# Turning three unrolled head tiles into a loop, moving GpSimd pads and the key bias to VectorE, and moving one weight block

## The diff under test

On all engines the three tiles after the first become turns of a hardware loop. TensorE does the last block of a tile's first unit after the transposes of the second softmax instead of before them. The four memsets of padding move from GpSimd to VectorE, in the forget stage, and TensorE's wait for them goes. The bias rows of the keys, which VectorE made in one operation and ScalarE copied in four, are written by VectorE in four operations of half the partitions.

```diff
--- before.py
+++ after.py
@@ -257,7 +257,6 @@
         vec_done = sem("vec_done")
         act_done = sem("act_done")
         zeros_set = sem("zeros_set")
-        pads_set = sem("pads_set")
         h_set = sem("h_set")
         sq_set = sem("sq_set")
         acc_set = sem("acc_set")
@@ -349,23 +348,13 @@
         def _(pool):
 
             pool.memset(v_area[:].bitcast(F32), 0.0).then_inc(zeros_set, 1)
-            for layer in range(DEPTH):
-
-                pool.wait_ge(forget_mm, layer + 1)
-                pool.memset(q_rest(2, 0)[half(1), :].bitcast(F32), 0.0).then_inc(pads_set, 1)
-                pool.wait_ge(pads_set, 4 * layer + 1)
-                pool.memset(q_rest(2, 1)[half(0), :].bitcast(F32), 0.0).then_inc(pads_set, 1)
-                for n, part in enumerate((PT_HI, PT_LO)):
-                    pool.wait_ge(pads_set, 4 * layer + 2 + n)
-                    zeros = area[:, part + PT_OFF[-1] - P:part + PT_OFF[-1]]
-                    pool.memset(zeros.bitcast(F32), 0.0).then_inc(pads_set, 1)
 
 
         @block.tensor
         def _(pe):
             c = Counts(pe, [w_set, u_set, acc_set, rstd_set, up_set, g_set, h_set, wf_set, staged,
                             rows_set, qk_set, v_set, exp_set, prob_set, pt_set, o_sq, o_rstd, o_set,
-                            tail_read, m_set, pads_set])
+                            tail_read, m_set])
 
             def three(dst, hi, lo, x_hi, x_lo, start, stop, **kw):
 
@@ -522,8 +511,9 @@
                 pe.wait_ge(staged, c.next(staged, 2))
                 unit(0, 0, 3)
                 turn_values(0)
-                unit(0, 3)
+                unit(0, 3, 7)
                 turn_probs(1)
+                unit(0, 7)
                 unit(1, 0, 2)
                 weighted(1, 1, False, True)
                 pe.wait_ge(rows_set, c.next(rows_set, 2))
@@ -558,8 +548,6 @@
                 if before:
                     diff_norm()
                 pe.wait_ge(qk_set, c.next(qk_set, 2))
-                if not before:
-                    pe.wait_ge(pads_set, c.next(pads_set, 4))
                 stick_scores(0)
                 unit(3, 5)
                 pe.wait_ge(staged, c.next(staged))
@@ -597,7 +585,7 @@
 
             def mixer():
                 heads(False)
-                for _t in range(1, NT):
+                with c.turns(1, NT) as _t:
                     heads(True)
 
                 def gate(k, first_block=0, end=UNIT):
@@ -802,12 +790,6 @@
                 act.wait_ge(forget_in, c.next(forget_in))
                 hi(run_rounded, tile(4)).then_inc(forget_out, 1)
 
-            def key_bias():
-                act.wait_ge(forget_in, c.next(forget_in))
-                for branch in (1, 0):
-                    for hd in range(2):
-                        hi(k_bias(branch, hd)[half(1 - hd), :], tile(6)[half(1 - hd), :])
-
             def split_qk(branch, which, k):
                 split(k % SLOTS)
                 qk_hi(branch, which, k)
@@ -915,7 +897,6 @@
                     qk_hi(2, 2, 1)
                 else:
                     split_qk(2, 2, 1)
-                    key_bias()
                 c.skip(staged)
                 if before:
                     output_square()
@@ -954,7 +935,7 @@
             def mixer(layer, gain):
                 forget(layer)
                 heads(0, False)
-                for t in range(1, NT):
+                with c.turns(1, NT) as t:
                     heads(t, True)
                 rest_of_tile(NT, project=False)
                 output_square()
@@ -1101,6 +1082,11 @@
                 stage_qk(2, 0, 0)
                 y, soft, neg, run = tile(3), tile(2), tile(6), tile(4)
                 dve.wait_ge(forget_mm, c.next(forget_mm))
+                for part in (PT_HI, PT_LO):
+                    zeros = area[:, part + PT_OFF[-1] - P:part + PT_OFF[-1]]
+                    dve.memset(zeros.bitcast(F32), 0.0)
+                for hd in range(2):
+                    dve.memset(q_rest(2, hd)[half(1 - hd), :].bitcast(F32), 0.0)
                 dve.tensor_tensor(y, ps[:, AUX, :], rstd[:], ALU.mult).then_inc(vec_done, 1)
                 dve.wait_ge(vec_done, c.next(vec_done))
                 dve.tensor_scalar(y, y, par[:, bass.ds(layer + P_FB, 1)], None, ALU.add).then_inc(forget_in, 1)
@@ -1125,8 +1111,13 @@
                 stage(1, 1.0)
                 dve.scalar_tensor_tensor(neg, run_hi, mask(2), base_r[:], ALU.mult, ALU.add).then_inc(vec_done, 1)
                 dve.wait_ge(vec_done, c.next(vec_done))
-                dve.scalar_tensor_tensor(neg, soft, mask(3), neg, ALU.mult, ALU.add).then_inc(forget_in, 1)
-                c.skip(forget_in)
+                for branch in (1, 0):
+                    for hd in range(2):
+                        o = half(1 - hd)
+                        last = dve.scalar_tensor_tensor(k_bias(branch, hd)[o, :], soft[o, :], mask(3)[o, :],
+                                                        neg[o, :], ALU.mult, ALU.add)
+                last.then_inc(vec_done, 1)
+                dve.wait_ge(vec_done, c.next(vec_done))
 
             def stage(k, scale):
                 take(k, scale)
```

## The computation

```python
for l in range(DEPTH):                       # DEPTH = 2
    h = h + 0.5 * _swiglu(_rmsnorm(h, ffn1_norm[l]), ffn1_w1[l], ffn1_w3[l], ffn1_w2[l])
    u = _rmsnorm(h, mix_norm[l])
    z = u @ w_in[l]
    (a_q, a_k, a_v, b_q, b_k, b_v, b_f, c_q, c_k, c_v, g) = jnp.split(z, split_idx, axis=-1)
    o_a = _diff_attention(a_q, a_k, a_v, ...)              # 4 heads, two softmaxes subtracted
    o_b = _forgetting_attention(b_q, b_k, b_v, b_f, ...)   # 8 heads, bias from a running sum
    o_c = _stick_breaking_attention(c_q, c_k, c_v)         # 8 heads
    gates = jax.nn.sigmoid(g.reshape(b, s, N_BRANCH, D_MODEL))
    m = (gates[:, :, 0] * (o_a @ proj_a[l]) + gates[:, :, 1] * (o_b @ proj_b[l])
         + gates[:, :, 2] * (o_c @ proj_c[l]))
    h = h + m @ w_out[l]
    h = h + 0.5 * _swiglu(_rmsnorm(h, ffn2_norm[l]), ffn2_w1[l], ffn2_w3[l], ffn2_w2[l])
return _rmsnorm(h, final_norm)
```

## Where the time went without the edit

| | before |
|---|---|
| time, median of 3 runs (lowest, highest) | 2615.7 us (2615.27, 2617.48) |
| time of the profiled execution | 2615.27 us |
| span of the profiled execution | 2613.5 us |
| TensorE (PE) busy | 2579.9 us, 99% |
| VectorE (DVE) busy | 1429.5 us, 55% |
| ScalarE (ACT) busy | 1104.7 us, 42% |
| GpSimd (POOL) busy | 7.0 us |
| chain that ended last | PE 91%, DVE 4%, ACT 2%, issue 2% |
| mean granted TensorE clock | 0.998 |
| DMA | 91 GB/s over the span |

### Profiler output for the unedited kernel

One profiled execution on the slowest core, in us unless ns is written; L12 is line 12 of the kernel. 1 busy time (PEld: TensorE's weight loads), 2 busy tenths in 40 slices (PEclk: granted clock), 3 DMA queues, 4 the chain that ended last, 5 costly groups with the idle time before them and its releaser, 6 DMA issues.

```text
span 2613.5 us, 37200 instructions
## 1 busy us (share of the span) xinstructions
PE 2579.9 (99%) x11966; PEld 2142.6 (82%) x11966; DVE 1429.5 (55%) x2260; ACT 1104.7 (42%) x1856; POOL 7.0 (0%) x13
## 2 busy tenths in 40 slices
PE   7999999999999999999999999999999999999998
PEld 6888888888888888888888888888888888888886
DVE  5444347788854464444344443477787455544434
ACT  4333237776632243332233322477776223433322
POOL 0000000000000000000000000000000000000000
PEclk9999999999999999999999999999999999999999
DMA  4222331111122232222332222211111222322232
GB/s 166 96 96 97 103 106 57 65 58 57 57 90 97 95 113 96 96 96 102 108 105 96 96 97 105 89 65 60 62 57 57 100 93 95 115 96 96 97 105 104
DMA packets 65769, 238.07 MB, mean 91 GB/s; under 512 B 7296, under 2 KB 7552, under 8 KB 65408
## 3 DMA queue, kind: packets, MB, share of 16 engines
q1 hardware_dynamic: 65664, 236.79, 26.0%
HBM read 234.66 MB, written 2.10 MB: 91 GB/s over the span
## 4 chain that ended last, share of the span: by engine, by line
PE 91%; DVE 4%; ACT 2%; issue 2%; DMA 0%; DVEq 0%; ACTq 0%; SPq 0%
PE ps L372 29%; PE ps L374 28%; PE ps L373 28%; PE ps L504 2%; ACT area L738 2%; DVE stat L1166 1%; DVE w_lo L1030 1%; PE ps L454 1%; DVE area L1030 1%; PE ps L443 0%; PE ps L445 0%; PE ps L491 0%; PE ps L493 0%; DVE area L1160 0%; DVE scratch L1046 0%
## 5 line engine op out<-in xcount | busy, mean ns | idle before, releaser
L738 ACT ACTIVATE w_hi<-w_raw 128x1024 fp32r<-128x1024 f32 x441 | 468.6, 1063 | 1161.1 <-PE ps L374 1160.2
L372 PE MATMUL ps<-u_hi,w_hi 128*128 128x512 f32 x2368 | 928.6, 392 | 13.9 <-DVE w_lo L1030 13.5
L374 PE MATMUL ps<-u_hi,w_lo 128*128 128x512 f32 x2368 | 923.0, 390 | 0.0
L373 PE MATMUL ps<-u_lo,w_hi 128*128 128x512 f32 x2368 | 922.9, 390 | 0.0
L1030 DVE TENSOR_TENSOR w_lo<-w_raw,w_hi 128x1024 fp32r<-128x1024 f32 x441 | 538.9, 1222 | 313.8 <-ACT w_hi L738 305.7
L372 PEld LDWEIGHTS ps<-u_hi,w_hi 128*128 128x128 f32 x2368 | 445.2, 188 | 105.7 <-issue 13.1
L374 PEld LDWEIGHTS ps<-u_hi,w_lo 128*128 128x128 f32 x2368 | 445.1, 188 | 93.8
L373 PEld LDWEIGHTS ps<-u_lo,w_hi 128*128 128x128 f32 x2368 | 445.4, 188 | 90.8 <-issue 1.0
L372 PE MATMUL ps<-area,w_hi 128*128 128x512 f32 x1024 | 398.8, 389 | 0.4 <-DVE h L1050 0.4
L374 PE MATMUL ps<-area,w_lo 128*128 128x512 f32 x1024 | 398.4, 389 | 0.0
L373 PE MATMUL ps<-area,w_hi 128*128 128x512 f32 x1024 | 398.4, 389 | 0.0
(11 more groups left out here) (112 smaller groups left out, 1621.8 us busy)
## 6 DMA issues: line engine op xcount, KB each, us to landing
w_raw<-weights SPq DMA_DIRECT2D x441, 512.0 KB, 3.2
h<-x SPq DMA_DIRECT2D x2, 1024.0 KB, 7.3
out<-scratch SPq DMA_DIRECT2D x8, 256.0 KB, 2.2
scratch<-const_b SPq DMA_DIRECT2D x1, 512.0 KB, 10.7
scratch<-const_r SPq DMA_DIRECT2D x1, 320.0 KB, 10.3
scratch<-lambdas SPq DMA_DIRECT2D x1, 256.0 KB, 11.3
cst<-const SPq DMA_DIRECT2D x1, 137.0 KB, 2.2
par<-params SPq DMA_DIRECT2D x1, 94.0 KB, 2.0
```

Of the source, the lines that this page charges most:

```text
L372: pe.matmul(dst, hi, x_hi, start=start, stop=False, **kw)
L373: pe.matmul(dst, hi, x_lo, start=False, stop=False, **kw)
L374: return pe.matmul(dst, lo, x_hi, start=False, stop=stop, **kw)
L738: return act.activation(dst, src, ACT.Copy)
```

## On the chip

New time over old: 1.0104, so slower.

The changed kernel takes 2643.1 us (median of 5 runs, 2640.4 to 2644.8) against 2615.3 us: 1.0104 times the time before, 95% interval 1.0090 to 1.0118, so slower by 28 us. The forecast was 2625 us, 2615 to 2634. The direction was right and the size was not.

What follows compares the result with a forecast made beforehand. The prediction took PE, busy 99% of the span, to set the time. It summed 2615.7 + 6 (back edges) + 3.8 (forget stage), less up to 1 for the moved block, to about 2625 us, range 2615 to 2634.

Steps and rivals of the forecast that it cites:

- the price of a back edge: Loop of the three tile turns, four back edges in all: 1.5 us each, between 0 and 2.2, together 6 us.
- the 3.2 us gap behind the layer loop's branch: Only long-body back edge in the trace before: VectorE reached its next loop 3.2 us after the layers' branch.
- The forget stage: Before the stick scores: VectorE's 3.2 us added work against 1.3 us room; PE waits 1.9 us, 3.8 in two layers.
- 1.3 us of room: Forget stage: key parts done at 404.30, PE began the stick scores at 405.62, so 1.3 us of room.
- The moved weight block: Tile's first unit, last block moved behind the probabilities' transposes: gains at most 0.3 us a tile, up to 1 in all.
- The GpSimd wait: TensorE's removed wait on the GpSimd memsets: cost nothing, as no row of the waits shows it.

## Review

### Why the prediction fell short

**The main cause is VectorE's loop, at its two back edges per layer.** The change made loops on TensorE, ScalarE and VectorE, and only VectorE's cost much. By the spacing in which VectorE's instructions arrive, its loop of 305 instructions reached over four 8 KB blocks. Behind each branch back VectorE stood still while instruction blocks were fetched: at the first back edge for 2.70 us and once more for 0.71 us. TensorE waited 2.28 us for it at the first weighted product, and its granted clock then averaged 0.68 for 5.3 us. The four edges cost 4.6, 3.6, 4.8 and 5.1 us, 18.0 us together, of the 28 us by which the kernel got slower (2643.1 against 2615.3 us). Three runs show it. With VectorE's three turns written out again and all else as changed, the kernel took 2624.3 us. With 40 idle instructions ahead of VectorE's program and the loop kept, it took 2625.9 us, and no block was fetched on the queue that carries VectorE's instructions during the second and third turn. With 110 idle instructions, which leave the loop in four blocks, it took 2646.3 us; the four edges still cost about 15 us, and the start was 7.4 us longer with these instructions ahead of it. That the first block is no longer loaded because the fourth has pushed it out is concluded from when blocks arrive and from these two shifts; the trace has no record of what is loaded.

The Trainium skill, page "Runtime: NRT & Kernel Launch", section "Instruction fetch mechanics", says that a taken branch whose target is outside the loaded window has to wait for a DMA of the target's block. The trace agrees: three 8 KB blocks came behind the branch, and execution went on after the first. The page has an instruction memory of 32 KiB in two blocks of 16 KiB. VectorE's blocks measured 8 KB here, and with 40 idle instructions its loop ran two turns over three of them without a fetch, so for the size and the number of blocks the measurement decides.

**The step that failed: the price of a back edge.** The prediction took the 3.2 us gap behind the layer loop's branch as the model, which was the right row, covered about 1 us of it with queued work, and put each edge at 1.5 us, at most 2.2. Measured was 4.5 us on average, 18.0 instead of 6 us. TensorE's first wait alone was 2.1 to 2.3 us at the four edges, the forecast's upper bound, and two things were left out. The fetch stalls VectorE twice, not once: the loop began about 7 instructions ahead of a block's end, so the next block was missing too (0.71 us more for VectorE at the first edge, 0.3 to 0.5 us more waiting for TensorE at each). And TensorE's wait has a price behind it: at three of the four edges its granted clock averaged 0.68 to 0.72 for some 5 to 6 us, where it had been 1.00; the one edge without that drop cost 3.6 us, the others 4.6 to 5.1.

**The forget stage: right mechanism, term too small.** VectorE's added memsets and key bias operations were forecast to make TensorE wait 3.8 us in two layers; measured were 7.1. VectorE's added work was 4.0 us a layer, estimated at 3.2: the memsets moved the chain by 1.63 us (estimated 1.2), and the four half-height operations made it about 2.4 us longer (estimated 2.0). Since 1.3 us of room was taken up first, this small error became 2.7 instead of 1.9 us per layer. The other 1.6 us came in layer 1 alone: after TensorE's 2.54 us of waiting its granted clock fell, and its matmuls took 0.63 instead of 0.39 us for about 3 us. With the memsets and the key bias put back and the loops kept, the kernel took 2632.5 us and TensorE's wait ahead of the stick scores was gone.

**The moved weight block: no gain where a small one was forecast.** The prediction gave the move of a weight block behind the transposes up to 0.3 us a tile, up to 1 us in all. The transposes now start 0.7 us earlier and TensorE waits 0.42 us in the midst of them for the last softmax rows, eight times, 3.4 us; the first weighted product waits less. With only this move and the loops of TensorE and ScalarE left of the change, the kernel took 2617.6 us, 1.0011 times before (1.0001 to 1.0021), and each tile boundary came out about 0.2 us later. The entry into the loop and the exit from it, which have no back edge, came out later by as much as the back edges, which points to the move; in the changed kernel, though, the entry came out no later. No run has the move without the loops, so which of the two it is stays open.

**The GpSimd wait: free, as said.** TensorE's wait for GpSimd's memsets was forecast to have cost nothing. Where it was put back, no time appeared at it.

**The range.** With its highest price of 2.2 us at all four edges and 3.8 us for the forget stage, taken as a point, the forecast's sum comes to about 2628 us. The range went on to 2634 us, and no term stands for the last 6 us. Both kinds of TensorE stall were forecast, at 1.5 and 1.9 us, and in neither was the clock behind them counted.

### What to carry to other kernels

A hardware loop in place of written-out turns is cheap only where its back edge finds its instructions loaded: look in the trace for the time between the branch and the next instruction on each engine, and for instruction transfers behind it. If an engine that TensorE waits for stalls there, write the turns out on that engine alone (2643.1 to 2624.3 us here), or shift its program so that the loop lies in fewer blocks (2625.9 us). And when a change makes TensorE wait for some 2 us, add the slower clock that can follow to the price of the wait (here 1.0 to 1.6 us where it followed).

### What the runs showed of the hardware that was not expected

- The same loop of 305 VectorE instructions ran with a 0.3 us or a 3.1 us back edge, depending on 40 instructions placed ahead of it; a ScalarE loop of 333 instructions had 0.2 us.
- VectorE's instruction blocks were of 8 KB and came about 128 instructions apart in straight code; behind the first back edge the first instruction ran 3.1 us after the branch, with the first block's transfer starting 1.3 us after it.
- In the kernel after, TensorE waited for over 2 us at all four back edges and both forget stages. Four of these six waits (three back edges and one forget stage) were followed by a stretch of lower clock, and two of much the same length were not (the second back edge of layer 1, the forget stage of layer 2). With the forget stage put back it was the first back edge of layer 1 that had no such stretch (clock 1.00 over 6 us, the edge 3.0 us), and the second had one (0.72, 4.8 us).
